# Another order for the first transfers of a two-block transformer kernel

## The chip, the cores and the metric

The kernel runs on one NeuronCore of one Trainium2 chip. The metric is the device time of one execution in microseconds (us). The engines are TensorE (PE, with weight loads shown apart as PEld), VectorE (DVE), ScalarE (ACT), GpSimd (POOL) and SyncE (SP). SP, ACT and POOL issue DMA transfers, each into a queue of its own; 16 DMA engines of the core carry them out.

## The reference

The reference is a chain of two blocks over 256 tokens of width 1024, in f32. The first block has two layers (a convolution mixer with attention to a memory, and sparse attention with the same memory); the second block has an RWKV mixer, a state-space mixer and 32 experts, two for each token. The change touches only the inputs of what stands at the very start:

```
mem_h = rmsnorm(mem, mem_norm)                      # mem: 256 x 1024
for layer in range(2):
    h = rmsnorm(x, mix_norm[layer])                 # x: 256 x 1024
    mkv = (mem_h @ mem_w_kv[layer])                 # 1024 x 512 for each layer
    mem_k = rmsnorm(mkv[keys], mem_k_gain[layer]);  mem_v = mkv[values]
    z = h @ a_w_in[layer]                           # first layer, 1024 x 2560
```

Each of these normalizations divides a token's row by its root mean square and multiplies it by a gain for every feature.

## The kernel before

The program is a sequence of stages. Inside a stage every engine has its own list of instructions, and semaphores order them; between stages all engines meet at a barrier (L217). SP's list holds the transfers of weights: a `Stream` of units of up to 2 MB each goes through four slots of `weight_slots`, and `prefetch(sp, end)` (L175 issues) loads all units below `end + 4` that are not loaded yet, each after a wait until the slot's last unit has been used.

The change lies in the first stage, `opening`. It does this, in the order of TensorE's list:

1. `turn_rows(0, ...)` transposes a tile of small parameter rows (`rows`, seven small transfers: norm gains and convolution weights), so that a gain for every feature stands as a column (`cols`). It needs the identity matrix, which is the first part of the table `const`, and the seven rows.
2. 32 rows of matmuls (L818) turn `mem` and scale each token by its root mean square at once: the right side is a diagonal `open_diag` made on DVE. The diagonal waits for the squares (half of them on ACT, L705, half on DVE, L738) and for a power of -0.5 on POOL (L667), which reads `minus_half` out of `const`.
3. ACT and DVE copy the turned blocks to `hT` with the gains (L710, L771).
4. `project_memory(0)` to `project_memory(3)` (L574) multiply `hT` with the two weight units `mem_w_kv` (16 rows of PE for each of the four). Between the first and the second stand two more transposes of rows, which GpSimd's queue loads, and a matmul that uses the part `hot` of `const` (L828).
5. The same turning for `x` (L840), then the transposes of the normalized keys.

The order of the transfers is written out by hand. SP's queue has `mem`, the whole of `const`, seven rows, `x`, the two units of `mem_w_kv`, then units of `a_w_in`. ACT's queue has the relative bias `table`, then seven small gains, two columns and `cmp_w` (semaphore `small_in`), all ahead of ACT's first computation. POOL's queue has ten further rows. Behind `opening` comes the stage `a_in`, which multiplies the turned `x` with `a_w_in`.

Of the kernel before, what the change touches and what calls it, by code (L numbers as in the profile page):

```python
# [32 lines left out]
P = 128  # L33
# [29 lines left out]
SH = SW // HD  # L63
# [7 lines left out]
RING = 4  # L71
# [13 lines left out]
def constants():  # L85

    i = np.arange(P)
    parts = {}
    parts["ident"] = np.eye(P)
    parts["strict_incl"] = np.concatenate([i[:, None] < i[None, :], i[:, None] <= i[None, :]], 1)  # L90
    level = []
    i = np.arange(P) % CT
# [8 lines left out]
    i = np.arange(P)  # L101
# [9 lines left out]
    parts["minus_half"] = np.full((P, 32), -0.5)  # L111
    parts["slot_row"] = np.broadcast_to(i % SLOTS, (P, P))
    parts["noughts"] = np.zeros((P, UC))
    at, n = {}, 0
# [70 lines left out]
def program(nc, a, out, at, dumps=()):  # L185

    with ExitStack() as ctx:
# [10 lines left out]
        def sem(name):  # L198

            used.append(nc.alloc_semaphore(name=f"{name}_{len(seen)}_{len(used)}"))  # L200
            return used[-1]
# [23 lines left out]
        const = sb("const", [P, n_const])  # L225
        x = sb("x", [P, NT, D])
        hT = sb("hT", [P, KD, S])

        def c_(name):
            lo, hi = at[name]  # L230
            return const[:, lo:hi]
# [14 lines left out]
        stream = Stream(slots, [ctx.enter_context(nc.semaphore(f"weights_landed_{s}")) for s in range(RING)])  # L246
# [344 lines left out]
        row_list = []  # L591
        for tile, group in enumerate(rows_of):
            r = 0
# [23 lines left out]
        def everywhere(v, n, off=0):  # L617

            return bass.AP(v.tensor, v.offset + off, [[0, P], [1, n]])
# [16 lines left out]
        def opening(mem, rows, table, hb, kn, kv, sq, st):  # L636
# [3 lines left out]
            cleared, tabled, const_in, mem_in, x_in, first_rows, small_in, table_in = \  # L640
                (sem("open_" + s) for s in ("cleared", "tabled", "const_in", "mem_in", "x_in", "first_rows", "small_in",
# [9 lines left out]
            on_sp = [r for r in row_list if r[0] == 0]  # L651
# [3 lines left out]
            with meeting() as block:  # L655
# [22 lines left out]
                @block.sync  # L678
                def _(sp):
                    sp.dma_start(mem[:, :, :], a["mem"][0].rearrange("(t p) d -> p t d", p=P)).then_inc(mem_in, 16)  # L680
                    sp.dma_start(const[:, :], a["const"]).then_inc(const_in, 16)
                    sp.wait_ge(cleared, 1)
                    for tile, r, n, src in on_sp:
                        sp.dma_start(rows[r:r + n, tile, :], src).then_inc(first_rows, 16)
                    sp.dma_start(x[:, :, :], a["x"][0].rearrange("(t p) d -> p t d", p=P)).then_inc(x_in, 16)
                    for l in range(2):
                        stream.done[u0 + l] = (full, NT * (l + 1))
                    stream.prefetch(sp, u0 + 2)
                    sp.wait_ge(small_in, 16 * (len(gain_rows) + 3))
                    sp.wait_ge(bias_out, 16)  # L690

                @block.scalar
                def _(act):
                    act.wait_ge(tabled, 1)
                    act.dma_start(table[0:NBK, :], a["rel_bias"]).then_inc(table_in, 16)
                    for name, v, n in gain_rows:
                        lo = g_at[name][0]
                        act.dma_start(gains[:, lo:lo + n], everywhere(v, n)).then_inc(small_in, 16)
                    for i, v in enumerate((a["ssd_dt_bias_2"], a["ssd_a_log_2"])):
                        act.dma_start(ssd_cols[:, i:i + 1], bass.AP(v.tensor, v.offset, [[1, SH], [1, 1]]))\  # L700
                            .then_inc(small_in, 16)
                    act.dma_start(cmp2[:, :, :, :], a["cmp_w2"].rearrange("i (k p) d -> p i k d", p=P))\
                        .then_inc(small_in, 16)
# [95 lines left out]
                def _(pe):  # L799
# [10 lines left out]
                    pe.wait_ge(first_rows, 16 * len(on_sp))  # L810
# [16 lines left out]
                    pe.wait_ge(table_in, 16)  # L827
                    pe.matmul(ps[0:NH, 6, :], table[0:NBK + 1, :], c_("hot")[0:NBK + 1, :],  # L828
# [2706 lines left out]
```

## Time and profile before

| what | value |
|---|---|
| median of 3 runs | 1843.35 us (1843.03 to 1848.51) |
| the profiled execution, its own time | 1842.64 us |
| its span | 1840.8 us |
| PE busy over the span | 1685.7 us (92%) |
| end of the stage `opening` | about 60 us from the span's start |
| idle of PE ahead of its first matmul | 12.8 us |
| idle of PE ahead of the first memory projection | 4.4 us |

The span runs from the first to the last instruction; the execution's own time has 1.84 us around it. All times below are us from the start of the span. A timeline row gives the start, the duration, the engine, the line and the operation; ACTq and SPq are the queues' issues of transfers. The stretch of interest is the first 60 us, about 3% of the execution; the page over all of the span shows it only as its first slice.

### The profile page before, as it was taken

How to read it: one execution, taken by the hardware profiler on the slowest of the kernel's cores; microseconds unless marked ns; L12 is line 12 of the kernel's file. 1: busy time of each engine (PE TensorE's matmuls, PEld its weight loads, DVE VectorE, ACT ScalarE, POOL GpSimd, SP SyncE). 2: the span in 40 equal slices, each digit the busy share in tenths (PEclk: the TensorE clock that was granted, in tenths of full speed). 3: DMA queues.
4: the chain of work that ended last, by engine and by line, in shares of the span. 5: the costliest groups of instructions: out<-in, count | busy, mean ns of one | idle time of the engine just before them, and what ended most of it. 6: DMA issues, size and time to landing. Idle time of an engine off the chain costs nothing. (4 is left out here: it accounts for less than half of the span.)

```text
span 1840.8 us, 31321 instructions
## 1 busy us (share of the span) xinstructions
PE 1685.7 (92%) x13407; PEld 1199.2 (65%) x13431; DVE 920.8 (50%) x1471; ACT 600.9 (33%) x875; POOL 34.2 (2%) x53
## 2 busy tenths in 40 slices
PE   6988999899789999998889999979979999999996
PEld 3876888665568887987887895557744444444442
DVE  2566555524965555877765776645642212121112
ACT  1425444313754443433003664534321111111110
POOL 2000000000000000010000000000000000000000
PEclk9999999998999999999999999989989999999998
DMA  8244554233065553520002442443579999999993
GB/s 304 104 183 144 194 194 176 92 120 118 1 226 197 196 195 106 177 95 14 3 4 93 168 153 69 160 161 109 211 295 424 426 428 426 428 427 428 426 427 155
DMA packets 101753, 379.91 MB, mean 206 GB/s; under 512 B 9964, under 2 KB 20319, under 8 KB 89083
## 3 DMA queue, kind: packets, MB, share of 16 engines
q1 hardware_dynamic: 99595, 377.50, 53.0%
q8 instruction: 98, 1.61, 0.4%
q10 hardware_dynamic: 1680, 0.43, 0.1%
q14 instruction: 28, 0.23, 0.0%
q0 software_dynamic: 352, 0.15, 0.0%
HBM read 376.92 MB, written 1.14 MB: 205 GB/s over the span
## 5 line engine op out<-in xcount | busy, mean ns | idle before, releaser
L1309 PE MATMUL ps<-mlp_h,mlp_w_hi 128*128 128x512 f32 x512 | 177.2, 395 | 0.0
L3161 PE MATMUL ps<-weight_slots,moe_h 128*64 128x512 f32 x528 | 155.8, 596 | 6.9 <-DMA weight_slots<-in_w_exp_up 3.2
L1375 DVE TENSOR_TENSOR mlp_w_lo<-weight_slots,mlp_w_hi 128x2048 fp32r<-128x2048 f32 x60 | 134.8, 2289 | 45.7 <-ACT mlp_w_hi L1343 45.7
L3161 PE MATMUL ps<-moe_slots,moe_h 128*64 128x512 f32 x496 | 148.0, 593 | 3.8 <-DMA moe_slots<-in_w_exp_up 3.8
L3241 DVE TENSOR_TENSOR moe_hidT<-moe_silu,ps 128x256 f32<-128x256 f32 x32 | 13.5, 421 | 237.0 <-ACT moe_silu L3198 237.0
L1307 PE MATMUL ps<-mlp_h,mlp_w_lo 128*128 128x256 f32 x448 | 125.8, 281 | 0.0
L1343 ACT ACTIVATE mlp_w_hi<-weight_slots 128x2048 fp32r<-128x2048 f32 x60 | 111.4, 1905 | 43.0 <-PE ps L138 43.0
L3161 PEld LDWEIGHTS ps<-weight_slots,moe_h 128*64 128x64 f32 x528 | 50.5, 138 | 106.6 <-issue 105.7
L1309 PEld LDWEIGHTS ps<-mlp_h,mlp_w_hi 128*128 128x128 f32 x512 | 93.1, 188 | 17.2 <-issue 0.3
L136 PE MATMUL ps<-mlp_w_hi,mlp_hid_hi 128*128 128x512 f32 x256 | 101.4, 396 | 0.0
L138 PE MATMUL ps<-mlp_w_hi,mlp_hid_lo 128*128 128x512 f32 x256 | 101.3, 396 | 0.0
L137 PE MATMUL ps<-mlp_w_lo,mlp_hid_hi 128*128 128x512 f32 x256 | 101.3, 396 | 0.0
L307 PE MATMUL ps<-const 128*128 128x512 bf16 x309 | 74.8, 391 | 24.5 <-PEq L217 23.2
L3196 ACT ACTIVATE moe_grown<-ps 128x512 f32<-128x512 f32 x32 | 19.2, 599 | 209.1 <-PE ps L3161 209.1
L1307 PEld LDWEIGHTS ps<-mlp_h,mlp_w_lo 128*128 128x128 f32 x448 | 85.0, 190 | 2.8
L3248 DVE SCALAR_TENSOR_TENSOR moe_y_lo<-ps,moe_slot_gate,moe_y_hi 128x512 fp32r<-128x512 f32 x32 | 24.0, 751 | 112.6 <-ACT moe_y_hi L3201 112.6
L3161 PEld LDWEIGHTS ps<-moe_slots,moe_h 128*64 128x64 f32 x496 | 47.8, 137 | 49.1 <-issue 49.1
L3178 PE MATMUL ps<-moe_slots,moe_hidT 128*64 128x512 f32 x336 | 76.7, 599 | 1.0 <-DVE moe_hidT L3241 1.0
L3201 ACT ACTIVATE moe_y_hi<-ps,moe_slot_gate 128x512 fp32r<-128x512 f32 x32 | 22.0, 687 | 152.6 <-PE ps L3178 152.6
L307 PEld LDWEIGHTS ps<-const 128*128 128x128 bf16 x330 | 30.8, 99 | 61.8 <-issue 30.5
L574 PE MATMUL ps<-weight_slots,hT 128*128 128x512 f32 (+2 forms) x160 | 60.5, 540 | 6.4 <-DMA weight_slots<-in_mem_w_kv 4.4
L2680 PE MATMUL ps<-weight_slots,hT 128*128 128x512 f32 x128 | 63.1, 616 | 0.0
(641 smaller groups left out, 3939.6 us busy)
## 6 DMA issues: line engine op xcount, KB each, us to landing
weight_slots<-in_w_exp_gate SPq DMA_DIRECT2D x22, 2048.0 KB, 22.9
moe_slots<-in_w_exp_up SPq DMA_DIRECT2D x21, 2048.0 KB, 27.9
moe_slots<-in_w_exp_down SPq DMA_DIRECT2D x21, 2048.0 KB, 26.6
weight_slots<-in_w_in SPq DMA_DIRECT2D x20, 2048.0 KB, 7.8
weight_slots<-in_w_up SPq DMA_DIRECT2D x16, 2048.0 KB, 7.8
weight_slots<-in_w_down SPq DMA_DIRECT2D x16, 2048.0 KB, 7.6
weight_slots<-in_w_exp_up SPq DMA_DIRECT2D x11, 2048.0 KB, 26.9
weight_slots<-in_w_exp_down SPq DMA_DIRECT2D x11, 2048.0 KB, 25.4
```

The source lines that it names most:

```text
L136: pe.matmul(dst, left[0], right[0], start=start, stop=False, skip_group_check=inside)
L137: pe.matmul(dst, left[0], right[1], start=False, stop=False, skip_group_check=inside)
L138: return pe.matmul(dst, left[1], right[0], start=False, stop=stop, skip_group_check=inside)
L307: pe.matmul(ps[:, bank], nought[:, 0:P], nought[:, 0:UC], start=True, stop=True)
L574: mm = pe.matmul(dst, h[:, k, t * P:(t + 1) * P], w[:, k, c0:c0 + width], start=(first and k == 0), stop=(last and k == kc - 1))
L1307: pe.matmul(ps[:, m, 0:S], lo, h_both[:, k, 0:S], start=False, stop=False, skip_group_check=True)
L1309: mm = pe.matmul(ps[:, m], hi, h_both[:, k, :], start=(k == 0), stop=(k == KD - 1), skip_group_check=True)
L1343: act.activation(piece_slot(w_split[0], jj), raw_piece(jj), ACT.Copy).then_inc(w_hi, 1)
L1375: dve.tensor_tensor(piece_slot(w_split[1], jj), raw_piece(jj), piece_slot(w_split[0], jj).bitcast(F32), ALU.subtract).then_inc(w_lo, 1)
L2680: mm = pe.matmul(z_bank(g, t), hT[:, k, t * P:(t + 1) * P], w[:, k, :], start=(k == 0), stop=(k == KD - 1))
L3161: mm = pe.matmul(ps[side(kind), 0, :], h_sel[:, k, :], w[kind][:, k, :], start=(k == 0), stop=(k == KD - 1))
L3178: mm = pe.matmul(ps[side(h), 3, :], hid_T[:, f, :], w_down[:, f, h * UC:(h + 1) * UC], start=(f == 0), stop=(f == nm - 1))
```

## The change

The first transfers are issued in another order and from other queues. The constant `minus_half` is moved behind the identity in the table `const`, and the table is loaded in two pieces: a first one of 160 columns (identity and `minus_half`) and the rest, which has a semaphore of its own, `const_rest`. The first weight unit is issued ahead of `x`. The seven rows of tile 0 go to ACT's queue, ahead of `table`; the gains, the two columns and `cmp_w` go to SP's queue, behind the second weight unit. TensorE waits for `const_rest` ahead of the matmul with `hot`.

```
--- before.py
+++ after.py
@@ constants()
     parts["ident"] = np.eye(P)
+    parts["minus_half"] = np.full((P, 32), -0.5)
     parts["strict_incl"] = ...
...
-    parts["minus_half"] = np.full((P, 32), -0.5)
@@ opening(), sync
                     sp.dma_start(mem[:, :, :], ...).then_inc(mem_in, 16)
-                    sp.dma_start(const[:, :], a["const"]).then_inc(const_in, 16)
-                    sp.wait_ge(cleared, 1)
-                    for tile, r, n, src in on_sp:
-                        sp.dma_start(rows[r:r + n, tile, :], src).then_inc(first_rows, 16)
-                    sp.dma_start(x[:, :, :], ...).then_inc(x_in, 16)
+                    begun = at["minus_half"][1]
+                    sp.dma_start(const[:, 0:begun], a["const"][:, 0:begun]).then_inc(const_in, 16)
                     for l in range(2):
                         stream.done[u0 + l] = (full, NT * (l + 1))
+                    stream.prefetch(sp, u0 + 1 - RING)
+                    sp.dma_start(x[:, :, :], ...).then_inc(x_in, 16)
+                    sp.dma_start(const[:, begun:], a["const"][:, begun:]).then_inc(const_rest, 16)
+                    stream.prefetch(sp, u0 + 2 - RING)
+                    for name, v, n in gain_rows:
+                        sp.dma_start(gains[:, lo:lo + n], everywhere(v, n)).then_inc(small_in, 16)
+                    ... (ssd_dt_bias, ssd_a_log, cmp_w2 likewise, all on small_in)
                     stream.prefetch(sp, u0 + 2)
+                    sp.wait_ge(const_rest, 16)
                     sp.wait_ge(small_in, 16 * (len(gain_rows) + 3))
                     sp.wait_ge(bias_out, 16)
@@ opening(), scalar
+                    act.wait_ge(cleared, 1)
+                    for tile, r, n, src in on_act:
+                        act.dma_start(rows[r:r + n, tile, :], src).then_inc(first_rows, 16)
                     act.wait_ge(tabled, 1)
                     act.dma_start(table[0:NBK, :], a["rel_bias"]).then_inc(table_in, 16)
-                    for name, v, n in gain_rows:
-                        act.dma_start(gains[:, lo:lo + n], everywhere(v, n)).then_inc(small_in, 16)
-                    ... (ssd_dt_bias, ssd_a_log, cmp_w2 likewise)
                     act.wait_ge(mem_in, 16)
@@ opening(), tensor
                     pe.wait_ge(table_in, 16)
+                    pe.wait_ge(const_rest, 16)
                     pe.matmul(ps[0:NH, 6, :], table[0:NBK + 1, :], c_("hot")[0:NBK + 1, :], ...)
```

On SP's queue, at the start of the program, stood before (`const` in one piece, then the rows, then `x`):

```order
1 L680 DMA mem<-in_mem 128x2x1024
2 L681 DMA const<-in_const 128x2544
3 L684 DMA rows<-in_mem_norm 8x128
4 L684 DMA rows<-in_mix_norm 16x128
5 L684 DMA rows<-in_kv_norm 8x128
6 L684 DMA rows<-in_mlp_norm 16x128
7 L684 DMA rows<-in_attn_norm_g 8x128
8 L684 DMA rows<-in_ffn_norm_g 8x128
9 L684 DMA rows<-in_a_conv_w 18x128
10 L685 DMA x<-in_x 128x2x1024
11 L175 DMA weight_slots<-in_mem_w_kv 128x8x512 x2
12 L175 DMA weight_slots<-in_a_w_in 128x8x512 x4
```

and now (the last rows of the piece are the first of the ten small transfers that `small_in` counts):

```order
1 L680 DMA mem<-in_mem 128x2x1024
2 L682 DMA const<-in_const 128x160
3 L175 DMA weight_slots<-in_mem_w_kv 128x8x512
4 L686 DMA x<-in_x 128x2x1024
5 L687 DMA const<-in_const 128x2384
6 L175 DMA weight_slots<-in_mem_w_kv 128x8x512
7 L691 DMA gains<-in_b_q_gain 128x64
8 L691 DMA gains<-in_k_gain 128x192
```

The first weight unit has moved from behind `const`, the rows and `x` to behind the 160 columns; the second weight unit stands behind the rest of `const`.

On ACT's queue, ahead of its first activation, stood before:

```order
1 L695 DMA table<-in_rel_bias 32x12
2 L698 DMA gains<-in_b_q_gain 128x64
3 L698 DMA gains<-in_k_gain 128x192
4 L698 DMA gains<-in_mem_q_gain 128x128
5 L698 DMA gains<-in_mem_k_gain 128x128
6 L698 DMA gains<-in_ssd_d 128x32
7 L698 DMA gains<-in_b_router_group 128x4
8 L698 DMA gains<-in_b_router_expert 128x32
9 L700 DMA ssd_cols<-in_ssd_dt_bias 32x1
10 L700 DMA ssd_cols<-in_ssd_a_log 32x1
11 L702 DMA cmp_w<-in_cmp_w 128x4x64
12 L705 ACT_TABLE_LOAD
```

and now:

```order
1 L706 DMA rows<-in_mem_norm 8x128
2 L706 DMA rows<-in_mix_norm 16x128
3 L706 DMA rows<-in_kv_norm 8x128
4 L706 DMA rows<-in_mlp_norm 16x128
5 L706 DMA rows<-in_attn_norm_g 8x128
6 L706 DMA rows<-in_ffn_norm_g 8x128
7 L706 DMA rows<-in_a_conv_w 18x128
8 L708 DMA table<-in_rel_bias 32x12
9 L710 ACT_TABLE_LOAD
10 L710 ACTIVATE open_squared,open_stat<-mem 128x1024
```

Eight issues stand ahead of the table load where eleven stood.

On TensorE, at the start of the program, the matmuls keep their order; the waits of the row that reads `hot` now name `const_rest` too:

```order
5 L574 MATMUL ps<-weight_slots,hT 128x512 [waits weights_landed_0,open_memT_a_21_18,open_memT_v_21_17]
6 L574 MATMUL ps<-weight_slots,hT 128x512 x7
7 L806 MATMUL ps<-const,rows 128x128 [waits rows_landed]
8 L806 MATMUL ps<-const,rows 128x128
9 L834 MATMUL ps<-const,table 12x512 [waits open_const_rest_21_3,open_table_in_21_8]
```

This piece is of the change alone; before, its last row waited for `open_table_in` only.

## Rows read from the trace of the kernel before

**Rows 1.** Waits of PE, 0 to 70 us: us in total, times, longest.
```profile
PE ps L801 <- DMA rows<-in_a_conv_w: 12.8, 1, 12.8
PE ps L574 <- DMA weight_slots<-in_mem_w_kv: 4.4, 1, 4.4
```

**Rows 2.** Timeline of the opening: start us, duration us, engine, line, operation.
```profile
0.74 0.42 POOL L658 MEMSET rows<- 128x384 f32 x1 [0.29 <-POOLq L3520]
...
0.90 0.41 ACTq L695 DMA_DIRECT2D table<-in_rel_bias  x1
1.24 0.46 SPq L681 DMA_DIRECT2D const<-in_const  x1
...
4.71 0.54 POOL L661 DMA_DIRECT2D rows<-in_ssd_conv_b  x1
...
6.40 0.66 ACTq L702 DMA_DIRECT2D cmp_w<-in_cmp_w  x1
...
7.09 1.28 ACT L705 ACT_TABLE_LOAD   x1 [7.09 <-issue]
8.39 1.06 ACT L705 ACTIVATE open_squared<-mem 128x1024 f32<-128x1024 f32 x1
...
10.16 0.72 POOL L667 TENSOR_TENSOR open_stat<-open_stat,const 128x2 f32<-128x2 f32 x1
11.00 0.48 DVE L734 TENSOR_SCALAR open_diag<-const,open_stat 128x128 f32<-128x128 f32 x2 [4.04 <-POOL open_stat L667]
...
13.00 5.79 PE L818 MATMUL ps<-open_diag,mem 128*128 128x128 f32 x32
...
18.83 0.47 ACT L710 ACTIVATE hT<-ps,cols 128x256 f32<-128x256 f32 x1 [0.42 <-PE ps L818]
...
23.22 8.80 PE L574 MATMUL ps<-weight_slots,hT 128*128 128x512 f32 x16 [4.42 <-DMA weight_slots<-in_mem_w_kv]
...
33.12 20.87 PE L574 MATMUL ps<-weight_slots,hT 128*128 128x512 f32 x48
```

**Rows 3.** Turning matmuls, 13 to 17 and 17.5 to 19 us: ns min/median/max.
```profile
L818 PE MATMUL ps<-open_diag,mem x19: 420/421/422, 13.0 to 16.8; 128*128 128x128 f32 x19
...
L818 PE MATMUL ps<-open_diag,mem x12: 275/276/297, 17.3 to 18.5; 128*128 128x128 f32 x12
```

**Rows 4.** Windows: PE, PEld, DVE, ACT, POOL busy; then granted clock, DMA share, GB/s.
```profile
24.00:26.00 2.00, 2.00 (x4) 0.81 (x3) 0.00 (x0) 0.00 (x0) 0.00 (x0) 0.53 1.04 384
...
28.00:30.00 2.00, 2.00 (x6) 0.94 (x5) 0.00 (x0) 0.00 (x0) 0.00 (x0) 1.00 1.05 387
...
38.00:40.00 2.00, 2.00 (x6) 0.90 (x5) 0.00 (x0) 0.00 (x0) 0.00 (x0) 1.00 0.04 13
...
50.00:52.00 2.00, 2.00 (x6) 0.91 (x5) 0.00 (x0) 0.00 (x0) 0.00 (x0) 1.00 0.00 0
```

**Rows 5.** DMA issues: count, KB each, median us from issue to landing.
```profile
weight_slots<-in_mem_w_kv SPq DMA_DIRECT2D x1, 2048.0 KB, 18.0
...
const<-in_const SPq DMA_DIRECT2D x1, 1272.0 KB, 8.5
mem<-in_mem SPq DMA_DIRECT2D x1, 1024.0 KB, 5.0
x<-in_x SPq DMA_DIRECT2D x1, 1024.0 KB, 11.9
cmp_w<-in_cmp_w ACTq DMA_DIRECT2D x1, 128.0 KB, 16.5
...
rows<-in_ssd_conv_b POOLq DMA_DIRECT2D x1, 12.0 KB, 6.4
```

**Rows 6.** DMA queues, 19 to 20 us (q1 SP's, q10 ACT's): packets, MB, share.
```profile
q1 hardware_dynamic: 157, 0.32, 91.0%
q10 hardware_dynamic: 155, 0.04, 18.4%
```

More of the change, by code:

```diff
@@ L639, in opening @@
                 sb("open_diag", [P, 2, NT, P], on=opened), sb("open_stat", [P, 2, 2, NT], on=opened)
-            cleared, tabled, const_in, mem_in, x_in, first_rows, small_in, table_in = \
-                (sem("open_" + s) for s in ("cleared", "tabled", "const_in", "mem_in", "x_in", "first_rows", "small_in",
+            cleared, tabled, const_in, const_rest, mem_in, x_in, first_rows, small_in, table_in = \
+                (sem("open_" + s) for s in ("cleared", "tabled", "const_in", "const_rest", "mem_in", "x_in", "first_rows", "small_in",
                                             "table_in"))
@@ L650, in opening @@
             u0 = unit["mem_kv"]
-            on_sp = [r for r in row_list if r[0] == 0]
+            on_act = [r for r in row_list if r[0] == 0]
             on_pool = [r for r in row_list if r[0]]
@@ L680, in _ @@
                     sp.dma_start(mem[:, :, :], a["mem"][0].rearrange("(t p) d -> p t d", p=P)).then_inc(mem_in, 16)
-                    sp.dma_start(const[:, :], a["const"]).then_inc(const_in, 16)
-                    sp.wait_ge(cleared, 1)
-                    for tile, r, n, src in on_sp:
-                        sp.dma_start(rows[r:r + n, tile, :], src).then_inc(first_rows, 16)
-                    sp.dma_start(x[:, :, :], a["x"][0].rearrange("(t p) d -> p t d", p=P)).then_inc(x_in, 16)
+                    begun = at["minus_half"][1]
+                    sp.dma_start(const[:, 0:begun], a["const"][:, 0:begun]).then_inc(const_in, 16)
                     for l in range(2):
                         stream.done[u0 + l] = (full, NT * (l + 1))
+                    stream.prefetch(sp, u0 + 1 - RING)
+                    sp.dma_start(x[:, :, :], a["x"][0].rearrange("(t p) d -> p t d", p=P)).then_inc(x_in, 16)
+                    sp.dma_start(const[:, begun:], a["const"][:, begun:]).then_inc(const_rest, 16)
+                    stream.prefetch(sp, u0 + 2 - RING)
+                    for name, v, n in gain_rows:
+                        lo = g_at[name][0]
+                        sp.dma_start(gains[:, lo:lo + n], everywhere(v, n)).then_inc(small_in, 16)
+                    for i, v in enumerate((a["ssd_dt_bias_2"], a["ssd_a_log_2"])):
+                        sp.dma_start(ssd_cols[:, i:i + 1], bass.AP(v.tensor, v.offset, [[1, SH], [1, 1]]))\
+                            .then_inc(small_in, 16)
+                    sp.dma_start(cmp2[:, :, :, :], a["cmp_w2"].rearrange("i (k p) d -> p i k d", p=P))\
+                        .then_inc(small_in, 16)
                     stream.prefetch(sp, u0 + 2)
+                    sp.wait_ge(const_rest, 16)
                     sp.wait_ge(small_in, 16 * (len(gain_rows) + 3))
@@ L693, in _ @@
                 def _(act):
+                    act.wait_ge(cleared, 1)
+                    for tile, r, n, src in on_act:
+                        act.dma_start(rows[r:r + n, tile, :], src).then_inc(first_rows, 16)
                     act.wait_ge(tabled, 1)
                     act.dma_start(table[0:NBK, :], a["rel_bias"]).then_inc(table_in, 16)
-                    for name, v, n in gain_rows:
-                        lo = g_at[name][0]
-                        act.dma_start(gains[:, lo:lo + n], everywhere(v, n)).then_inc(small_in, 16)
[L699 to L703, printed above, removed]
                     act.wait_ge(mem_in, 16)
@@ L809, in _ @@
                     pe.wait_ge(const_in, 16)
-                    pe.wait_ge(first_rows, 16 * len(on_sp))
+                    pe.wait_ge(first_rows, 16 * len(on_act))
                     turn_rows(0, 7, S)
```

## The prediction

> **What bounds the opening now.** I read the waits of TensorE first, because it is busy for 92% of the span and the question is where it isn't. It idles twice in the opening: 12.8 us until the last of the seven rows lands, and 4.4 us until the first unit of `mem_w_kv` lands [rows 1]. Next the timeline, followed from both waits backwards [rows 2]. The turning of `mem` begins at 13.00 and lasts 5.79; the last block of `hT` is out at 18.83 + 0.47 = 19.30; the first projection begins at 23.22, when its weights are in. From there TensorE works without a gap to 33.12 + 20.87 = 53.99 and on into the turning of `x`. So the opening ends later or earlier by what the first projection's start and duration give.
>
> A second look at the same timeline: the first projection takes 8.80 for 16 rows, 0.55 each, the three others 20.87 for 48, 0.435 each [rows 2]. The granted clock explains it: 0.53 between 24 and 26 us and 1.00 between 28 and 30 [rows 4], the levels of 1.2 and 2.4 GHz; the low level stands behind the idle stretch. The turning shows the same in its durations: 421 ns for the first 19 rows, 276 ns for the last 12 [rows 3], after 12.8 us of idling.
>
> **The diagonal.** ACT issues eleven transfers from 0.90 to 6.40 + 0.66 = 7.06, then loads its table at 7.09 and takes the square at 8.39; POOL's power starts at 10.16 and the diagonal at 11.00 [rows 2]. This chain hangs on ACT's issues, since `mem` lands about 5.7 (5.0 after its issue) [rows 5]. Now eight issues stand ahead of it, the first after the clearing of `rows` (0.74 + 0.42 = 1.16), say at 1.3. ACT's pitch was 6.16 / 11 = 0.56; the table alone took 0.41. Between 0.45 and 0.56 I take 0.49: 1.3 + 8 x 0.49 = 5.2, bounds 4.9 and 5.8. The table load shifts from 7.09 to 5.2, by 1.9, and the diagonal with it, from 11.00 to 9.1; the first turning matmul can go about 0.4 later (one of two diagonals, 0.24, and the wait), 9.5. POOL must have `minus_half` by then; it is in the 160 columns, 80 KB behind `mem`, so due soon after 5.7. The added wait for `cleared` on ACT has all eight issues and the square behind it, and costs the 0.4 that is counted (1.3 for 0.90).
>
> **The seven rows.** Before, they stood in SP's queue behind `const` (1272 KB, landing at 1.24 + 8.5 = 9.7) and landed at 12.8 [rows 1, 2, 5]. On ACT's queue the last issue is at about 1.3 + 6 x 0.49 = 4.2. Two bounds for the landing. Short: 3.5 after the issue, as little as the sum allows since `mem` with 1024 KB took 5.0; that gives 7.7. Long: the nearest row is POOL's seventh row transfer, of 24 rows, issued at 4.71 and landed 6.4 later, at 11.1 [rows 2, 5]; with 6.4 on ACT's queue it is 10.6. It was served beside packets of `const` (10 KB a row), which don't stand there any more; the weights' packets are 2 KB. Beside those, SP's and ACT's queues moved 157 and 155 packets in one us [rows 6]: they take turns packet by packet. The seven transfers have 82 rows, one packet each (8 + 16 + 8 + 16 + 8 + 8 + 18), so half a us at that pace, and perhaps three times that if they are spread unevenly over the engines. I take 9, between the two, which lies just below the diagonal's 9.5. So the diagonal decides, and the turning begins at 9.5 instead of 13.00.
>
> The Trainium skill ("DMA: Bandwidth & Descriptors", Issuing engines are not separate DMA queues) speaks against this part: transfers issued on several engines run on the same 16 DMA engines and interleave, so only the issue time is saved. By that the rows would land no sooner for another queue. The trace agrees that they share engines, but the rows waited for their order behind `const` in one queue, and that is what goes. The same page (Queues, rings and completion order) has an engine drain 9 to 17 descriptors of one queue before it switches; the trace disagrees here, with 157 packets against 155.
>
> **The first weights.** Ahead of them stand now 1024 KB and 80 KB instead of 1024, 1272, rows and 1024 KB. At 387 GB/s (28 to 30 us, only weights moving) [rows 4] the 2.1 MB take 5.4; with `mem` in at 5.7, the 80 KB at 0.2 and about 1 for the small packets between, they land at 12.3. From the other side: they landed at 23.2; the 1272 KB and 1024 KB that go are 6.1 us at that rate, giving 17.1 with all the small packets of before still in the way. The bounds are 11.5 and 17.1; I take 12.3, since most gains come later now.
>
> **The first projection.** The turning from 9.5 lasts 5.79 as before, and `hT` is complete 19.30 - 13.00 = 6.3 after its start, at 15.8. The weights are there. It starts at 15.85, which is 23.22 - 15.85 = 7.4 earlier. The gap between turning and projection is then 0.5 instead of 4.4, so TensorE should keep the level of 2.4 GHz that it reached in the turning: 16 x 0.435 = 7.0 instead of 8.80, another 1.8. Sum 9.2; the projection ends at 22.8 instead of 32.0.
>
> **What was hidden and must stay so.** `const_rest`: 1.05 MB of `x` and 1.22 MB after the weights, 5.9 at 387 GB/s, so 18.2 (23 from the long bound); TensorE asks for it behind two transposes at 23. Cover of 5; gone only at the far end. Second weights: 5.4 later, 23.6 to 28.4; asked for at 22.8 + 1.1 + 7.0 = 30.9. The ten small transfers behind them have by their shapes 1472 packets (7 x 128 + 64 + 512); at 312 a us (both queues together) or 155 [rows 6] that is 4.7 or 9.5, so they are in between 28.3 and 37.9. DVE asks for them behind the second projection and its square, at about 32; what hangs on them on TensorE, the transposes of the keys, comes only behind the turning of `x`, after 44.8, so even the far end is hidden. `x`: 12.3 + 2.7 = 15.0, for squares at 16 and a diagonal that is used at 44.8. The units of `a_w_in` finish near 38 as before, because the same bytes go out (the queue ran empty at 38 to 40 and at 50 to 52 [rows 4]); the two that wait for used slots are issued relative to the projections. SP's queue holds nothing that stops: its waits stand at the end of the stage. So the rest of the opening and all later stages shift by 9.2. Ends of this shift: 8.6 with ACT's pitch of 0.56, and 9.5 with 0.45.
>
> **The time.** The terms are times of the profiled execution, 1842.64 on its own (1840.8 of span and 1.84 around it). 1842.64 - 9.2 = 1833.4. The median of the runs shown is 0.7 above it, so 1834.1. A difference of about 0.3%, 5.5 us, is what a measurement of this kernel can tell from none.
>
> **Rivals.**
> 1. The rows come late on ACT's queue. At 10.6 the turning starts at 10.8, the gain is 7.9, 1835.4. If they keep their 12.8, it starts at 13.0, `hT` is ready at 19.3, weights in: 3.9 + 1.8 = 5.7, 1837.6. For it: gains on ACT's queue took long, `cmp_w` 16.5 [rows 5]. Against: those had ten transfers of 128 rows each around them. By the section on issuing engines of the Trainium skill's page "DMA: Bandwidth & Descriptors", the rows would keep their place among the bytes; that is this case.
> 2. The weights or the clock come late. With weights at 17.1 the start is 17.1, the gain 6.1 + 1.8 = 7.9. If TensorE stays at 1.2 GHz to the end of the turning, its last 12 rows take 0.2 each for 0.1 (19 rows from 13.0 to 16.8, 12 from 17.3 to 18.5 [rows 3]), 1.2 in all, and the 1.8 above is lost too: 9.2 - 3.0 = 6.2, 1837.1. With both, 4.9, 1838.4.
> 3. It is given back later: a stage behind the opening waits for something whose time doesn't shift, and the time stays within 2 of before, 1841 to 1845. For it: these rows show the opening alone. Against: every later transfer is issued on a use of its slot, and the queue is empty at 50.
> 4. Slower: the rows starve on ACT's queue behind the big transfers. The projection starts 6.6 after they land, and even with the clock kept it is later than before from a landing at 18.5. Like `cmp_w`, at 6.40 + 16.5 = 22.9, it would start at 29.5 and lose 4.4: 1847.7. Against it: equal turns [rows 6].
>
> **Chances.** Forecast, diagonal decides (1833 to 1835.5): 0.60. Rival 1: 0.15. Rival 2: 0.10. Rival 3: 0.12. Rival 4: 0.03. Rivals 1 and 2 lie mostly, not all, on the faster side of 1837.8, say 0.19 of their 0.25; faster 0.79, same 0.18, slower 0.03. The range goes from 1832, for a rate or clock better than taken, to 1839, which takes in rivals 1 and 2.
>
> **What would show it.** Table load on ACT near 5.2; diagonal near 9.1; first turning matmul at 9.5 and released by the diagonal, not by rows; first projection at 15.9 without a wait for `mem_w_kv`, its 16 rows in 7.0; the matmul with `hot` without a wait; the turning of `x` from 44.8 for 53.99. A wait for rows beyond 10.5, one for weights, a slow first projection, or a later stage with more idle time would prove it wrong.

## The result, and the profile after

| | before | changed |
|---|---|---|
| median of 20 runs each, us | 1845.54 (1839.76 to 1849.55) | 1839.65 (1836.66 to 1844.03) |
| ratio, with its 95% interval | | 0.9967 (0.9959 to 0.9975) |
| the profiled execution's own time | 1842.64 | 1839.52 |
| first instruction of ACT in the stage behind `opening` | 60.19 | 51.16 |

The change makes the kernel faster, by 0.33% or 5.9 us. The forecast was 1834.1 with a gain of 9.2, and the time lies 0.65 above the range's upper end of 1839. The page's head and its busy row show where to look; first the busy row of the kernel before, then head and row of the changed one:

```profile
PE 1685.7 (92%) x13407; PEld 1199.2 (65%) x13431; DVE 920.8 (50%) x1471; ACT 600.9 (33%) x875; POOL 34.2 (2%) x53
...
span 1837.7 us, 31324 instructions
...
PE 1691.4 (92%) x13407; PEld 1204.0 (66%) x13431; DVE 921.0 (50%) x1471; ACT 601.6 (33%) x875; POOL 34.3 (2%) x53
```

TensorE's idle time is span less busy: 1840.8 - 1685.7 = 155.1 before, 1837.7 - 1691.4 = 146.3 now. So 8.8 us of waiting went. But the same 13407 matmul records are busy for 5.7 us more, though the first projection alone became 1.7 shorter. Matmuls somewhere run slower. First the waits of TensorE in 0 to 70 us (in total, times, longest), which answer to [rows 1]:

```profile
PE ps L806 <- DMA rows<-in_a_conv_w: 9.8, 1, 9.8
...
PE ps L574 <- DVE hT L776: 0.6, 1, 0.6
```

The wait for the weights is gone, and what is left there is a wait for `hT` itself. The two waits are 6.8 shorter together (12.8 + 4.4 before, 9.8 + 0.6 now); the other 2.0 of the 8.8 went behind the opening. The wait for the rows is 3.0 shorter, but it is still the rows that TensorE waits for. The timeline (start, duration, engine, line, operation), which answers to [rows 2]:

```profile
1.74 0.43 SPq L175 DMA_DIRECT2D weight_slots<-in_mem_w_kv  x1
...
3.81 0.33 ACTq L706 DMA_DIRECT2D rows<-in_a_conv_w  x1
...
4.63 1.28 ACT L710 ACT_TABLE_LOAD   x1 [4.63 <-issue]
...
4.96 8.08 SPq L691 DMA_DIRECT2D gains<-in_b_q_gain  x1
...
7.68 0.72 POOL L667 TENSOR_TENSOR open_stat<-open_stat,const 128x2 f32<-128x2 f32 x1
...
8.53 0.48 DVE L739 TENSOR_SCALAR open_diag<-const,open_stat 128x128 f32<-128x128 f32 x2 [1.34 <-POOL open_stat L667]
...
9.76 0.44 PE L806 MATMUL ps<-const,rows 128*128 128x128 f32 x1 [9.76 <-DMA rows<-in_a_conv_w]
...
10.00 5.28 PE L823 MATMUL ps<-open_diag,mem 128*128 128x128 f32 x32
...
15.88 7.11 PE L574 MATMUL ps<-weight_slots,hT 128*128 128x512 f32 x16 [0.61 <-DVE hT L776]
...
23.14 1.02 PE L834 MATMUL ps<-const,table 33*12 33x512 f32 x2
24.09 20.87 PE L574 MATMUL ps<-weight_slots,hT 128*128 128x512 f32 x48
...
44.80 3.73 PE L846 MATMUL ps<-open_diag,x 128*128 128x128 f32 x32
```

The diagonal is made at 8.53 and done at 9.01; the rows' first matmul starts at 9.76, when the last row is in. The first projection starts at 15.88 (23.22 before) and lasts 7.11 (8.80 before). The matmul with `hot` has no wait. The turning of `x` starts at 44.80, 9.0 before the time it had, and the next stage at 51.16 for 60.19: the opening is 9.03 shorter in this execution, just about the forecast's 9.2.

So the loss lies behind the opening. In this pair setting the nth matmul of the one trace against the nth of the other gives how far the change is ahead:

| us from the start, before | 70 to 116 | 157 | 215 to 300 | 428 to 518 | 571 to 720 | 765 to 850 | 917 to 1097 | 1150 to 1200 | end |
|---|---|---|---|---|---|---|---|---|---|
| ahead by, us | 9.0 | 8.3 | 8.1 | 7.3 | 5.7 | 4.7 | 4.2 | 2.2 | 3.1 |

It is lost in steps of 0.2 to 2 us, and a part comes back at the end. Where the steps were followed up, one of the two executions was granted 1.2 GHz in a stretch in which the other had 2.4. The step near 725 shows it best. TensorE idles 2.17 at a stage's boundary in both, then multiplies eleven matmuls of noughts; in the windows the number behind the five busy times is the granted clock (0.72 in the first). The changed kernel:

```profile
721.96 3.69 PE L307 MATMUL ps<-const 128*128 128x512 bf16 x11 [2.17 <-PEq L217]
...
538.00:540.00 2.00, 2.00 (x10) 1.62 (x9) 0.44 (x1) 2.00 (x2) 0.00 (x0) 0.72 0.35 76
722.00:724.00 2.00, 2.00 (x8) 0.85 (x9) 1.19 (x2) 1.09 (x2) 0.64 (x2) 0.80 0.00 0
724.00:726.00 2.00, 2.00 (x7) 1.10 (x6) 0.88 (x2) 1.15 (x1) 0.30 (x1) 0.50 0.00 0
```

The kernel before, at the same places of the program, some 6 to 8 us later:

```profile
727.71 2.53 PE L307 MATMUL ps<-const 128*128 128x512 bf16 x11 [2.17 <-PEq L217]
...
546.00:548.00 2.00, 2.00 (x14) 1.79 (x13) 1.12 (x1) 2.00 (x2) 0.00 (x0) 1.00 0.62 153
728.00:730.00 2.00, 2.00 (x11) 0.80 (x9) 0.94 (x2) 0.84 (x2) 0.88 (x2) 1.00 0.00 0
```

The same idle gap of 2.17 is followed by 3.69 for the same work in the one and 2.53 in the other: the granted clock fell to 0.50 in the one alone, and no wait of another kind stands beside it.

### The profile page after: what moved, and what is told of

Same layout as the page of the kernel before. It is cut to its first block and busy times, and to the rows that moved or that the text cites. A ratio compares the mean times of both kernels' runs of the same rounds, so it can differ in the third digit from the quotient of the medians.

```text
span 1837.7 us, 31324 instructions
## 1 busy us (share of the span) xinstructions
PE 1691.4 (92%) x13407; PEld 1204.0 (66%) x13431; DVE 921.0 (50%) x1471; ACT 601.6 (33%) x875; POOL 34.3 (2%) x53
## 5 line engine op out<-in xcount | busy, mean ns | idle before, releaser
L3247 DVE TENSOR_TENSOR moe_hidT<-moe_silu,ps 128x256 f32<-128x256 f32 x32 | 13.5, 421 | 237.3 <-ACT moe_silu L3204 237.3
L1315 PEld LDWEIGHTS ps<-mlp_h,mlp_w_hi 128*128 128x128 f32 x512 | 94.1, 190 | 17.5 <-issue 0.3
L307 PE MATMUL ps<-const 128*128 128x512 bf16 x309 | 77.7, 402 | 24.5 <-PEq L217 23.2
## 6 DMA issues: line engine op xcount, KB each, us to landing
weight_slots<-in_w_exp_gate SPq DMA_DIRECT2D x22, 2048.0 KB, 23.2
```

The lines of the kernel that those rows point to most:

```text
L307: pe.matmul(ps[:, bank], nought[:, 0:P], nought[:, 0:UC], start=True, stop=True)
L1315: mm = pe.matmul(ps[:, m], hi, h_both[:, k, :], start=(k == 0), stop=(k == KD - 1), skip_group_check=True)
```

## The experiments

Three explanations were to be told apart: (1) the opening's gain is carried whole to the end, and the missing 3 us are an accident of the two profiled executions; (2) it is given back, by a wait or by the clock, whatever the opening does; (3) the gain in the clock at the first projection (1.8) is worth nothing in the end. From the later runs on there were three more: (D) the changed kernel has a lower clock behind the opening as a rule; (E) where low stretches fall hangs on how far the later stages are moved; (F) it hangs on the new order of the transfers.

The mean granted clock of each of these executions is known. Over all 270 of them, each set against the mean of its own kernel, the time falls by 12.6 us per 0.01 of mean clock (standard error 0.4), with a scatter of 1.4 us left over. So two columns stand in the table: the plain mean, and the mean at equal clock, which is moved along this slope to what it would be at 0.976. The column "opening" is the first instruction of ACT in the next stage, mean of the profiled executions.

| kernel | executions | opening | mean us | mean clock | at clock 0.976 |
|---|---|---|---|---|---|
| before | 136 | 60.4 | 1845.7 | 0.9757 | 1845.3 ± 0.1 |
| changed + 9.0 us of noughts | 12 | 60.4 | 1843.8 | 0.9773 | 1845.5 ± 0.4 |
| before, warm | 12 | 58.8 | 1846.2 | 0.9751 | 1845.0 ± 0.4 |
| weights alone | 12 | 56.5 | 1842.2 | 0.9753 | 1841.4 ± 0.4 |
| changed + 3.9 us of noughts | 12 | 56.3 | 1844.9 | 0.9748 | 1843.3 ± 0.4 |
| changed + 1.9 us of noughts | 12 | 55.0 | 1840.7 | 0.9756 | 1840.2 ± 0.4 |
| rows alone | 12 | 53.2 | 1840.2 | 0.9756 | 1839.7 ± 0.4 |
| changed | 44 | 51.9 | 1840.1 | 0.9743 | 1837.9 ± 0.2 |
| changed, warmed first | 6 | 49.6 | 1835.4 | 0.9753 | 1834.5 ± 0.6 |
| changed, warmed first, rows late | 12 | 48.7 | 1832.2 | 0.9771 | 1833.6 ± 0.4 |

(± is one standard error.) A gain at equal clock leaves out what a kernel wins or loses by its own clock; this has to be kept in mind for the three that warm TensorE, and for the changed kernel too, in whose opening 1.8 of the 8.5 us are clock. The slope was read off the same executions that it is used on, and was no part of the expectations below.

**The changed kernel again.** No edit.

> The changed kernel itself, again, beside the one before. Theory A (the opening is 7.2 us shorter by its waits and up to 1.8 by the clock; what is missing later are drops of the granted clock that fall elsewhere in each execution): 6 to 8 us faster than before in the median, and executions with the same mean granted clock differ by 7 to 9 us. Theory B (the change itself makes later stages wait or throttle more): 4 to 6 us faster, and the mean granted clock is lower than before's in every comparison.

Measured 1837.14, ratio 0.9954 (0.9937 to 0.9970). The profiled execution: rows waited for until 10.17, turning from 10.41 for 6.20, projection from 17.22 for 7.10. These six executions were faster than most: the same kernel was run twice more, below, and gave 1841.18 and 1839.74.

**The changed kernel, padded.** 42 matmuls of noughts, which compute nothing of the output, stand ahead of the turning of `x`:

```
                     pe.wait_ge(bias_made, 1)
+                    keep_warm(pe, 42)
                     for c in range(KD):
```

> The changed kernel with 42 matmuls of noughts (128x512 bf16, some 0.215 us each at full clock, 9.0 us) ahead of the turning of x, which gives back the 9.0 us by which the opening is shorter, with TensorE busy. Theory A (every us of the opening is carried to the end): 9 us slower than the change, so 2 to 3 us slower than before, if before loses less than 9 to it in the median. Theory B (a later stage swallows part of a shift): only about 6 us slower than the change, the same time as before.

Measured 1843.45, ratio 0.9984 (0.9972 to 0.9996). The padding in the trace:

```profile
45.20 9.01 PE L307 MATMUL ps<-const 128*128 128x512 bf16 x41
```

In the plain mean it is 3.8 slower than the changed kernel, for about 9 that theory A expected and 6 of theory B: as it stands, neither came. At equal clock, with the opening as long as before, the time is that of before (1845.5 ± 0.4 and 1845.3), 7.6 above the changed kernel for 8.5 us of opening. So at equal clock nothing else in the change makes the kernel faster or slower, to within a us. That its plain mean is 1.9 below before goes with its mean clock, the highest of all (0.9773, known to 0.0008 from 12 executions); why it was so high, nothing here shows.

**Before, kept warm.** 17 matmuls of noughts while TensorE waits for the weights:

```
                     pe.wait_ge(memT_a, KD // 2)
+                    keep_warm(pe, 17)
                     project_memory(0)
```

> The kernel before with 17 matmuls of noughts (3.7 us) in TensorE's wait for the first weights, so that it does not idle there. Theory A: the slow first projection of the profiled execution (8.80 for 7.0) goes, 1.8 us faster than before where the clock had dropped; in the median 0.5 to 1.8, since a stretch of 4.4 us idle need not drop it each time. Rival: the drop does not come from this idling: 0.

Measured 1846.78, ratio 1.0002 (0.9991 to 1.0014).

```profile
19.88 3.61 PE L307 MATMUL ps<-const 128*128 128x512 bf16 x16 [0.66 <-ACT hT L710]
23.55 7.03 PE L574 MATMUL ps<-weight_slots,hT 128*128 128x512 f32 x16
```

The projection takes 7.03, as in the changed kernel, with the weights still late. So the low level behind the idle stretch is what made it 8.80. The opening was 1.6 shorter, yet the total did not fall (1846.2 ± 0.6 for 1845.7), and the mean clock did not rise (0.9751 for 0.9757): what the first projection won at 2.4 GHz was lost at other places. That is explanation (3) in this kernel.

**Changed, warmed from the start.** A tile of noughts is cleared by DVE and multiplied 24 times ahead of the first wait, into a bank that is not read:

```
+                    dve.memset(sq[:, 0, 0, :], 0.0).then_inc(nought_in, 1)
...
+                    pe.wait_ge(nought_in, 1)
+                    for _ in range(24):
+                        pe.matmul(ps[:, 7], nought[:, 0:P], nought[:, 0:UC], start=True, stop=True)
                     pe.wait_ge(const_in, 16)
```

> The changed kernel with 24 matmuls of noughts on TensorE from about 1.3 us on (a piece of mem_sq cleared by DVE), so that the turning of mem runs at full clock: its 32 rows take 3.73 instead of 5.28 us. Theory A: 1.5 us faster than the change, the projection starts at 14.3, if its weights are there (I reckon they land at 12.3). Rival: the weights land at 15.9 and replace the wait: no gain.

Measured 1834.97, ratio 0.9947 (0.9928 to 0.9965).

```profile
9.98 3.74 PE L829 MATMUL ps<-open_diag,mem 128*128 128x128 f32 x32
14.32 7.10 PE L574 MATMUL ps<-weight_slots,hT 128*128 128x512 f32 x16 [0.61 <-DVE hT L778]
```

The turning takes 3.74 at the higher level, for 5.28 to 6.25 in the changed kernel, and the projection starts at 14.32. The opening is 2.3 shorter than in the changed kernel, for 1.5 expected. The plain mean of its six executions is 4.7 lower, with a standard error of 1.5; at equal clock it is 3.4.

**The weights alone.** In the kernel before, the first weight unit goes ahead of `x`:

```
-                    sp.dma_start(x[:, :, :], ...).then_inc(x_in, 16)
                     for l in range(2):
                         stream.done[u0 + l] = (full, NT * (l + 1))
+                    stream.prefetch(sp, u0 + 1 - RING)
+                    sp.dma_start(x[:, :, :], ...).then_inc(x_in, 16)
```

> The kernel before with one part of the change: the first weight unit issued ahead of x, nothing else. The wait for weights is 4.4 us before, and x is 2.7 us of transfer at 387 GB/s; so the first projection starts at 20.5 for 23.2 and the opening is 2.8 us shorter. Theory A (waits carry over one to one, executions scatter by the clock): 2 to 3 us faster at equal granted clock. Rival (only the rows' wait matters): 0.

Measured 1843.04, ratio 0.9980 (0.9963 to 0.9997). The rows were waited for until 13.5, as before, and the weights for another 1.8:

```profile
21.26 7.11 PE L574 MATMUL ps<-weight_slots,hT 128*128 128x512 f32 x16 [1.81 <-DMA weight_slots<-in_mem_w_kv]
```

The projection takes 7.11, so behind an idle stretch of 1.81 the higher level held where it did not behind one of 4.42. Of the 3.9 us by which this opening is shorter, 1.8 are that.

**The rows alone.** In the changed kernel, `x` and the rest of `const` go ahead of the first weights again:

```
-                    stream.prefetch(sp, u0 + 1 - RING)
                     sp.dma_start(x[:, :, :], ...).then_inc(x_in, 16)
                     sp.dma_start(const[:, begun:], ...).then_inc(const_rest, 16)
+                    stream.prefetch(sp, u0 + 1 - RING)
```

> The changed kernel without its first weights ahead: SP's queue has mem, the 160 columns, x, the rest of const, then both weight units; rows on ACT's queue, gains behind the weights. The turning starts at 9.8 to 10.2 as in the change, but the weights land about 5.9 us later than there, at 18 by my sum; the projection starts at 18, 2.1 later than in the change and 5 earlier than before. Theory A: 5 us faster than before at equal clock, 2 slower than the change.

Measured 1840.58, ratio 0.9968 (0.9953 to 0.9982).

```profile
17.90 7.11 PE L574 MATMUL ps<-weight_slots,hT 128*128 128x512 f32 x16 [1.24 <-DMA weight_slots<-in_mem_w_kv]
```

The rows were in at 10.0, but the weights are waited for again, for 1.2. This kernel keeps the rest of the change, too: the table in two pieces, and the gains behind the weights. With the same big transfers ahead, the weights are in at 17.9 for 23.2. At equal clock the weights alone give 4.0, this kernel 5.6, and the whole change 7.4, less than the 9.6 of their sum: the two chains end at the same projection, which starts when the later one is through.

**Rows late.** The kernel warmed from the start, with the wait for the rows and their turning moved behind the first three blocks:

```
                     pe.wait_ge(const_in, 16)
-                    pe.wait_ge(first_rows, 16 * len(on_act))
-                    turn_rows(0, 7, S)
                     for c in range(KD):
+                        if c == 3:
+                            pe.wait_ge(first_rows, 16 * len(on_act))
+                            turn_rows(0, 7, S)
```

> The kernel of e4_prewarm with the transpose of the seven rows put behind the first three blocks of the turning, so that the turning waits for the diagonal alone (8.8) and no longer for the rows (9.8 to 10.2). The projection should start at about 13.3, 1.0 earlier than in e4_prewarm and 2.6 earlier than in the change, if the first weights are in. Theory A: 1 us faster than e4_prewarm. Rival: the weights land later than 13.3 and the wait moves to them.

Measured 1831.99, ratio 0.9919 (0.9899 to 0.9939). Over these and six further executions, below, it is 0.9 ± 0.7 faster at equal clock than the kernel warmed first with the rows ahead, for 0.9 of the opening. This kernel computes all of the output, and it is the fastest of the study.

```profile
8.91 1.57 PE L830 MATMUL ps<-open_diag,mem 128*128 128x128 f32 x12 [0.74 <-DVE open_diag L741]
10.32 0.27 PE L808 MATMUL ps<-const,rows 128*128 128x128 f32 x1
...
13.44 7.10 PE L574 MATMUL ps<-weight_slots,hT 128*128 128x512 f32 x16 [0.61 <-ACT hT L716]
```

Here the diagonal does release the turning, at 8.91, and the rows cost no wait: this is the order of events that the forecast had assumed for the changed kernel.

**Before and changed in turn.** The two kernels were each profiled and timed again, no edit. The five texts in order: before, changed, before, changed, before.

> The kernel before, again, for a second look at its opening: does the first projection run at the low clock each time? If yes (8.8 us for its 16 rows), the 1.8 us that I counted for it is in every comparison; if it takes 7.0 here, the term exists in a part of the executions only.

> The changed kernel once more. So far the wait parts hold (at equal mean granted clock the change is 7.4 us faster than before), but the mean clock of its executions is 0.9748 against 0.9756, some 1 us. Theory C (the drops of the clock behind the opening fall by chance, and this difference is chance): with more executions both kernels have the same mean clock, and the change is 7 to 8 us faster in the mean. Theory D (the change has more low clock behind the opening, always): the mean clock stays 0.0008 lower and the gain 6 to 6.5 us. In its look: the opening ends at 51.2 to 52.5.

> The kernel before, as a kernel of its own beside the change. Theory C: mean clock as in the change; D: 0.0008 above it. In its look: first projection 8.7 us, opening ends at 60.2; low clock behind the opening 78 us as in the two looks so far (D) or somewhere between 75 and 100 (C).

> A further look at the change. Theory D: some 95 us of low clock behind the opening, as in its two looks so far; C: anything between 75 and 100. Turning of mem 5.3 to 6.4 us, rows land at 9.8 to 10.2.

> A further look at the kernel before. Theory D: some 78 us of low clock behind the opening; C: anything between 75 and 100. The first projection takes 8.7 us again; if it takes 7.0, its slow clock is not there in every execution.

Measured 1844.08, 1841.18, 1845.78, 1839.74 and 1846.96 (the last is before once more), with ratios to the kernel before of 0.9988 (0.9973 to 1.0002), 0.9978 (0.9966 to 0.9990), 1.0004 (0.9991 to 1.0018), 0.9967 (0.9952 to 0.9983) and 1.0009 (0.9996 to 1.0023). One row for the kernel before:

```profile
23.34 8.65 PE L574 MATMUL ps<-weight_slots,hT 128*128 128x512 f32 x16 [4.86 <-DMA weight_slots<-in_mem_w_kv]
```

With four profiled executions of each:

| four profiled executions of each | before | changed |
|---|---|---|
| turning starts | 13.00, 13.40, 12.91, 13.00 | 10.00, 10.41, 10.19, 10.12 |
| turning lasts | 5.79, 5.08, 5.74, 6.07 | 5.28, 6.20, 5.62, 6.25 |
| first projection starts | 23.22, 23.34, 23.10, 23.61 | 15.88, 17.22, 16.41, 16.98 |
| first projection lasts | 8.80, 8.65, 8.80, 9.34 | 7.11, 7.10, 7.11, 7.11 |
| next stage starts | 60.2, 60.2, 60.1, 61.1 | 51.2, 52.5, 51.7, 52.3 |
| us at the low level behind the opening | 76, 83, 76, 83 | 94, 96, 107, 99 |
| low stretches near 540 and near 725 | none | both, each time |

(1) falls in part: the opening is 8.5 shorter in the mean, and at equal clock 7.4 reach the end (6.7 are waits, the rest of the 8.5 is clock), but the plain mean is 5.6 lower. So about 2.9 us are given back, which is one half of (2), and not whatever the opening does. (D) holds in its numbers: the changed kernel has 0.9743 over 44 executions and before 0.9757 over 136, each ± 0.0002, so 0.0014 lower, and at 12.6 us per 0.01 this is 1.8 us; the gain that the opening's own clock should have brought is lost with it. The profiled executions exaggerate the difference: those of before took 1842.65 in the mean, 3.0 less than all, and those of the change 1842.7, 2.7 more than all. What the low stretches of the other executions look like, no trace shows.

**Small paddings.** To tell (E) from (F), the changed kernel with 9 and with 18 matmuls of noughts at the place of the 42:

```
                     pe.wait_ge(bias_made, 1)
+                    keep_warm(pe, 9)
                     for c in range(KD):
```

> The changed kernel with 9 matmuls of noughts (1.9 us) ahead of the turning of x. At equal mean clock 1.9 us slower than the change in either theory. Theory E (a shift of the later work against the clock's drops decides the mean clock): a mean clock that differs from 0.9743 by more than 0.0008, in a direction I can't tell; with 42 matmuls it was 0.9773. Theory F (the order of transfers decides): 0.9743.

> The changed kernel with 18 matmuls of noughts (3.9 us) there. At equal mean clock 3.9 us slower than the change. Theory E: the mean clock differs from 0.9743 or from that of e13_pad2 by more than 0.0008, so that the times of change, e13 and e14 don't stand in steps of 2 us. Theory F: 0.9743 in all three, steps of 2 us.

Measured 1840.66, ratio 0.9980 (0.9966 to 0.9994), and 1845.27, ratio 1.0003 (0.9992 to 1.0014). The mean clocks with 0, 1.9, 3.9 and 9.0 us of noughts are 0.9743, 0.9756, 0.9748 and 0.9773, the last three known to 0.0005 to 0.0008. The three with noughts stand at 0.9759 ± 0.0004 together, 0.0016 above the changed kernel, with one and the same new order of transfers; that speaks against (F). Of the two paddings here the first differs from 0.9743 by 0.0013, the second by 0.0005, and the two from each other by just the 0.0008 that (E) asked for, which with such errors says little. The plain means of the changed kernel and the two are 1840.1, 1840.7 and 1844.9, not in steps of 2, but each mean is only known to 0.4 to 0.7. And the clock does not follow the padding in any order. In the profiled executions the stretches near 540 and 725 are both there with 3.9 and with 9.0 us and absent with 1.9, where the rows also came 1.3 later (11.1). They are there as well in the kernel before when warmed and with the weights alone, neither of which has the new order as a whole, and in the rows alone and both profiles of the rows late; they are absent in the changed kernel warmed first.

(E) fares no better in these rows, if it means the time at which a stage comes. With 3.9 us of noughts the stage near 725 starts 0.05 us from where it starts in the kernel before (727.71), behind the same idle gap:

```profile
727.76 3.68 PE L307 MATMUL ps<-const 128*128 128x512 bf16 x11 [2.17 <-PEq L217]
```

It takes 3.68 there and 2.53 in the kernel before. And with 9.0 us of noughts the stage behind the opening starts at 60.4, among the four of before (60.1 to 61.1), and the low stretches are there. So neither the order of the transfers nor the shift alone sorts the profiled executions.

At equal clock the four stand at 1837.9, 1840.2, 1843.3 and 1845.5. That is 2.3, 5.4 and 7.6 for 1.9, 3.9 and 9.0 us of noughts, each known to 0.5: in order, though not in proportion.

**Rows late, again.** The fastest kernel, no edit.

> The kernel of e7_late_rows once more, the fastest so far (0.9919 with 6 executions, 1834.1 at a mean clock of 0.976). I expect 1832 to 1835 again, 11 to 13 us below before. If it is 1836 or more, the first 6 executions were lucky with the clock (0.9775).

Measured 1833.33, ratio 0.9935 (0.9913 to 0.9957), the turning from 8.98 and the projection from 13.51. Over both runs, 12 executions, the mean is 1832.2, 7.8 below the changed kernel and 13.4 below before; at equal clock it is 4.3 and 11.7.

## Why the prediction was right or wrong

- **The waits it starts from** were the right ones: with both cut, the opening is 9.0 shorter in the profiled pair and 8.5 in the mean of four, for 9.2.
- **ACT's queue and the diagonal: mechanism right, size a little off.** Table load at 4.63 for 5.2, diagonal at 8.53 for 9.1. The eight issues came at a pitch of 0.43 (1.19 to 4.63), just under the lower bound of 0.45.
- **The seven rows: wrong.** They were to land at 9, just below the diagonal, and landed at 9.76, 10.17, 9.95 and 9.88. So the rows decide, not the diagonal. 9 was a middle between two bounds that lay on either side of the other chain; the long bound, POOL's row with 6.4 us, was the better guide: the last of them took 5.95. The step "so the diagonal decides, and the turning begins at 9.5" failed by 0.5 in the profiled execution and 0.7 in the mean. What it rested on, "they take turns packet by packet" and "half a us at that pace", did not hold here: from 6 to 7 us, with all seven issued, SP's queue moved 149 packets and ACT's 20, in the next profile of this kernel 128 and none. Nor could the 157 and 155 packets of [rows 6] tell single turns from the bursts that the prediction holds against them: spread over 16 engines they are 10 on each, so the prediction's "the trace disagrees here" doesn't follow. The count was short as well: up to 9.76 ACT's queue moved 203 packets for the rows and `table`, which have 114 rows. This is the mild form of rival 1, whose own numbers (10.6, and a gain of 7.9) are nearer to the mean of four than the forecast is. By the section on issuing engines of the Trainium skill ("DMA: Bandwidth & Descriptors", Issuing engines are not separate DMA queues), that only the time of initiating is saved, they would have kept their 12.8; here they came 3.0 sooner. Which part of the change did that is not shown: the rows' queue, the cut of the table and the gains' move off ACT's queue came together in every run. By 9.76 SP's queue had moved 2.54 MB, by 12.76 before 2.84 MB, nearly as much, so the place behind `const` need not be the cause.
- **The first weights: right.** Issued at 1.74 and landed 10.9 later, at 12.6, for 12.3; there is no wait for them in any profiled execution of the change.
- **The first projection: right in its cause, late in its start.** 15.88 for 15.85 in the profiled execution, 16.6 in the mean of four, since the turning lasts 5.3 to 6.25 here; that is 6.7 earlier for 7.4. Its duration fell by 1.8 in the mean, as forecast, and the warmed kernel before shows that this is the clock.
- **What was hidden stayed hidden**: no wait for the rest of `const`, the second weights or `x`; the turning of `x` at 44.80 as forecast.
- **"So the rest of the opening and all later stages shift by 9.2": wrong.** This is the step that cost most. The shift is there at 116 us and shrinks to 3.1 in the profiled pair; in the means 8.5 us of opening become 5.6. The text had reckoned with the clock inside the opening, and put its change behind it at nothing, without a reason. The mean clock of the whole execution is lower by 0.0014 of full speed, where the 1.8 us won in the opening should have raised it by some 0.001 (an estimate: 3.6 us at half speed fewer, of 1840). In the profiled executions the low level took 76 to 83 us behind the opening before, and 94 to 107 after. Rival 3 had that it is given back, but by something that waits for a time that doesn't shift; there is no such wait in the profiled pair (the long ones behind the opening, such as 6.9 and 7.0 us for `moe_slots`, are alike), so its mechanism was wrong. At equal clock all ten kernels of the table carry the length of their opening to the end, to within about 2 us of one another.
- **The base: wrong by 2.** The sum was laid against 1843.35, the median of three runs; over 136 executions the kernel before has 1845.7. Of the 5.5 us between forecast and result, some 2.2 are this (1845.54 for 1843.35) and 3.3 are gain that was not there (9.2 - 5.9): about 0.7 for the rows and the slower turning, the rest, 2.6, behind the opening. Either miss alone would have left the time in the range (1843.35 - 5.9 = 1837.5, or 1845.54 - 9.2 = 1836.3). Three executions are too few to tell a base to 2 us.
- **Rivals 2 and 4** did not come: the weights were in time, the higher level held in the projection, and the rows did not starve. The sum of rival 2 "with both, 4.9" counts 1.2 too much: with weights at 17.1 a turning slower by 1.2 is hidden behind them, which leaves 6.1.

What stays open: why the mean clock of the changed kernel is lower, and why the stretches near 540 and 725 are granted the low level in some kernels and not in others, with the same idle gap ahead of them (3.40 and 2.17 in every profile). Neither the new order of the transfers nor the time at which the stage comes sorts these runs by itself.

## What to carry to other kernels

Where two chains end at one instruction, a forecast of the moment in the middle of its bounds should not be laid so close to the other chain: 0.5 us of error changes what is waited for, and the next edit with it (here, moving the wait for the rows behind work that doesn't need them). Time saved on waiting was carried to the end at equal clock, but part of it was given back by the clock. The executions of one kernel scatter with a standard deviation of 2.8 us here, so a saving of 9 needs a mean over tens of executions: the profiled pair shows 3.1 and the means of four profiled executions of each show none, for 5.6 in the means of all. The base of a forecast needs as many. Before spending noughts on the clock, look whether the mean clock of the whole run rises, not only the duration next to them.

## What the runs showed of the hardware

- **Small transfers do not always start beside a big one at once.** ACT issued the seven rows from 1.19 on and POOL its own from 1.47, with `mem` issued at 0.74. Between 2 and 4.5 us only SP's queue moved packets; ACT's first moved at about 5.0, when `mem`'s 1 MB is nearly through (239 packets of SP's queue by then), and POOL's after 5.5. The DMA queues of the changed kernel (queue, packets, MB, share), 2 to 4.5 us, then 4 to 5.5 us, then 6 to 7 us:

```profile
q1 hardware_dynamic: 179, 0.73, 80.9%
...
q1 hardware_dynamic: 276, 0.57, 98.0%
q10 hardware_dynamic: 34, 0.01, 2.6%
...
q1 hardware_dynamic: 149, 0.31, 89.4%
q10 hardware_dynamic: 20, 0.01, 2.2%
```

  So neither the start nor the stretch from 6 to 7 us has the equal packet counts of [rows 6]; this goes with the 5.95 us that the rows took from the last issue. It is not a fixed rule either: in the kernel before, `table`, issued at 0.90 on ACT's queue, had its packets between 3.0 and 4.0, among those of `mem`. What decides it is open. The Trainium skill ("DMA: Bandwidth & Descriptors", Latency and other measured facts) has a first byte about 0.6 us behind the issue for hardware queues; the issue at 1.19 had its first packet some 3.8 us later.
- **One issue can take 8 us.** SP's issue of the first gain took 8.08 us (4.96 to 13.04), 8.44 in another execution, with six transfers of up to 2 MB ahead of it; the issues ahead of it took 0.43 to 1.21. That the queue was full is the likely reason, but not shown. TensorE waited for nothing that stood behind it on SP's list; an urgent transfer there would have gone out that much later.
- **The scatter of the time goes with the clock.** Twenty executions of the kernel before lie between 1839.76 and 1849.55. Over the 270 whose mean granted clock is known, the standard deviation within a kernel is 2.8 us, and 1.4 when the clock is taken out.
